# Eight-column sums for the first norm, key sides ahead of query sides, last rows by halves

## The chip, the cores and the metric

The kernel runs on the 8 cores of one Trainium2 chip. Every core runs the same program on its own data, without talking to the others. The metric is device time in microseconds (us) of the slowest core. Engines: PE (TensorE, matrix products), DVE (VectorE), ACT (ScalarE), POOL (GpSimd), SP (SyncE, which issues most DMAs). Each engine works through its own instructions in order; semaphores order them against each other.

## The reference

Batch 1, 1024 tokens, model width 1024, fp32. What is computed:

```python
c_act = silu(c)
# layer 0: gated linear recurrence; layer 1: sliding-window attention
sh1, sc1, g1, sh2, sc2, g2 = split(c_act @ ada_w[l] + ada_b[l], 6)
h = rmsnorm(x, norm_mix[l]) * (1 + sc1) + sh1
y = mixer(h)                    # layer 0: q, forget gate f, value i, output gate g from h @ w_in
x = x + g1 * y
h = rmsnorm(x, norm_mlp[l]) * (1 + sc2) + sh2
x = x + g2 * (relu(h @ mlp_w1[l]) ** 2 @ mlp_w2[l])
# after layer 0: shared keys and values of the attention; at the end:
return rmsnorm(x, final_norm)
```

with `rmsnorm(x, gain) = x / sqrt(mean(x*x) + 1e-6) * gain`. In the recurrence, S_t = diag(f_t) S_{t-1} + k_t v_t^T and o_t = S_t^T q_t, for 8 heads of 128.

## The kernel before

Each core answers for 128 tokens of the output. It computes the first norm, the gates f and the values i of layer 0 for all 1024 tokens up to its own (the state needs them), and everything else for its own 128 tokens and a halo of 64. Weights stream in as units of 512 KB: ACT rounds a unit to `w_hi`, DVE writes the rest as `w_lo`, and PE makes three products of rounded halves (hi x hi, lo x hi, hi x lo) in place of one in fp32. `hi_upto` and `lo_upto` issue these splits at fixed places of ACT's and DVE's programs. All order is written out by hand.

The stages that matter here, in the order in which they run:

- *Start.* SP issues x in eight tiles of 512 KB (`x_all`), with the broadcast `c` (`cact`) after the sixth, then `vecs`, and 16 tiles of the first modulation (`first_ada`) with four weight units and `consts` among them. ACT squares each tile (line 557), DVE adds them in pairs (line 945), and PE multiplies each pair by a matrix of ones, two products of 512 columns, so that the sums stand in every partition of banks 0 and 1. Before the last square, ACT takes the sigmoid of c, and DVE makes `c_act`.
- *First norm.* ACT: `Ln`, `Exp`, `Copy` (lines 563 to 567) on 128x1024. DVE: `refine`, three operations of 128x1024 that improve 1/sqrt. Before that DVE has done `first_modulation(0)`, one weight unit and `first_modulation(1)` (two multiply-and-sum operations over `c_act` each, and two small ones).
- *First gates.* For each k of 8: DVE `scaled(k)` (line 948), ACT twice an Identity with gain and shift (`hf_all`, then the rounded `h`), DVE `first_lo` (the rest of h). PE (group 0 of the gates) waits for `h_ready`, and makes 24 products, three for each of eight token tiles, in eight banks. The first tile that is complete starts ACT on `Abs`, `Exp` (lines 593, 595), then `Ln` (line 603); DVE goes on from there to the keys' decays.
- *Queries.* 16 products for the own tokens' queries (tiles 0 to 7) and output gates (8 to 15), each followed on DVE by `both` (line 1019) and `lo_upto`. ACT fills `e_b`, the decays of 7 levels, with `decays`. Then `decay(0, ...)` in tiles 8 to 11 multiplies, level by level, the key side of `e_b` by `kT` and the query side by `qg` (line 1031). PE makes `scores` from them, and `merge` on DVE (lines 1065, 1071) writes them through masks to `a_own` and `a_halo`. `decay(1, ...)` runs between the merges of group 0, and gate tiles 14 and 15 too.
- *Last layer.* `wide` makes the two wide products (the output projection `so` and the second MLP matrix `m2`) into banks 0 and 1. `stream1` (lines 1278 to 1287) multiplies by the gate row, adds to `xt`, and sums the squares. ACT adds epsilon, POOL raises to -1/2, DVE scales. After `m2` that is the final norm with `fin`, and SP writes the output.

Lines named in what follows: 460 to 485 are SP's DMAs, 538 is `w_hi`, 887 `w_lo`, 894 the multiply-and-sum of the modulations, 430 `first_lo`, 1204 `diagonal`, 523 POOL's power, 848 ACT's step before it, 1294 and 1320 the scaling after it. All products of PE show line 1326 (the helper `mm`). Transposes show 1599.

## Time and profile before

| | |
|---|---|
| median of two runs | 766.92 us (764.81 and 769.03) |
| the profiled execution | 764.36 us |
| span of the slowest core in it (core 2) | 762.3 us |
| spans of the eight cores | 753.4 to 762.3 us |
| HBM read | 165.35 MB, 218 GB/s over the span |

The page and the views show core 2. A row of the timeline gives start, duration, engine, line, operation and what it wrote and read; the bracket is how long the engine idled before, and what ended that.
### The profile page before, as it was taken

What the parts mean: (1) busy time and instruction counts of PE and PEld (TensorE: products, weight loads), DVE (VectorE), ACT (ScalarE), POOL (GpSimd) and SP (SyncE); (2) the same over time, 40 slices, a digit from 0 to 9 for tenths busy, and PEclk for the clock granted to TensorE, in tenths of its full rate; (3) what the DMA queues carried; (4) which work ended last, traced back from release to release, by engine and by line L of the source; (5) the groups of instructions that cost most, each with busy time, mean ns of one, the idle gap of its engine ahead of it and who ended that gap; (6) DMA issues with size and microseconds to landing.
All of it is one profiled execution on the core that took longest, in us unless ns stands there. A gap on an engine that the chain in (4) does not pass through costs nothing.

```text
span 762.3 us, 9602 instructions; the slowest of 8 cores (753.4 to 762.3 us)
## 1 busy us (share of the span) xinstructions
PE 663.2 (87%) x3528; PEld 568.0 (75%) x3528; DVE 576.5 (76%) x918; ACT 404.5 (53%) x602; POOL 60.2 (8%) x112
## 2 busy tenths in 40 slices
PE   3289688999999989888877999999979788799995
PEld 1068556788777879777777999999978576688774
DVE  1898269796988775796577999898676836789885
ACT  4664662133461168622555666655555835778671
POOL 0010002322213210000000000010010000000000
PEclk9779999999999999999987999999989958789998
DMA  8987075999779997330124576799863873599830
GB/s 258 337 299 238 10 217 153 329 338 320 255 243 311 341 298 244 136 111 29 42 75 147 182 228 227 241 303 333 273 203 111 267 257 138 164 311 333 296 110 28
DMA packets 45486, 166.50 MB, mean 218 GB/s; under 512 B 4944, under 2 KB 5072, under 8 KB 45440
## 3 DMA queue, kind: packets, MB, share of 16 engines
q1 hardware_dynamic: 31280, 114.24, 46.3%
q0 software_dynamic: 14160, 51.65, 20.8%
q8 instruction: 28, 0.46, 0.3%
q14 instruction: 18, 0.15, 0.1%
HBM read 165.35 MB, written 0.52 MB: 218 GB/s over the span
## 4 chain that ended last, share of the span: by engine, by line
PE 47%; issue 32%; DVE 11%; DMA 4%; ACT 4%; SPq 1%; POOL 1%; DVEq 0%; POOLq 0%; ACTq 0%
PE bank L1326 47%; DMA raw<-in_weights 3%; DVE w_lo L887 2%; DVE e_b L1031 2%; DVE ada_raw L894 1%; DMA ada_raw<-in_ada 1%; DVE bank L995 1%; SPq L460 1%; DVE a_own L1065 1%; DVE lf_ring L991 0%; ACT w_hi L538 0%; ACT L603 0%; DVE x_all L948 0%; DVE ada_h L894 0%; DVE a_halo L1071 0%
## 5 line engine op out<-in xcount | busy, mean ns | idle before, releaser
L887 DVE TENSOR_TENSOR w_lo<-raw,w_hi 128x1024 fp32r<-128x1024 f32 x176 | 211.2, 1220 | 36.6 <-ACT w_hi L538 35.3
L1326 PE MATMUL bank<-w_hi,h 128*128 128x512 f32 x640 | 205.8, 404 | 18.2 <-DVE h L430 14.3
L538 ACT ACTIVATE w_hi<-raw 128x1024 fp32r<-128x1024 f32 x176 | 184.4, 1056 | 53.4 <-PE bank L1326 32.9
L1326 PEld LDWEIGHTS bank<-w_hi,h 128*128 128x128 f32 x640 | 121.9, 193 | 47.2 <-issue 18.3
L1326 PE MATMUL bank<-w_lo,h 128*128 128x512 f32 x320 | 127.5, 399 | 0.0
L1326 PE MATMUL bank<-hl,w_hi 128*128 128x384 f32 x288 | 87.8, 375 | 9.2 <-DVE hl L1144 9.2
L894 DVE CUSTOM_DVE_ANT_0 ada_raw<-ada_raw,cact 128x1024 f32<-128x1024 f32 x57 | 68.7, 1222 | 17.6 <-DMA ada_raw<-in_ada 17.3
L1326 PE MATMUL bank<-hl,w_lo 128*128 128x192 f32 x288 | 74.5, 259 | 0.0
L1326 PE MATMUL bank<-hid,w_hi 128*128 128x384 f32 x256 | 72.9, 359 | 0.0
L1326 PEld LDWEIGHTS bank<-w_lo,h 128*128 128x128 f32 x320 | 61.6, 193 | 13.7
L1326 PEld LDWEIGHTS bank<-hl,w_hi 128*128 128x128 f32 x288 | 55.9, 194 | 11.3 <-issue 9.8
L1326 PE MATMUL bank<-hid,w_lo 128*128 128x192 f32 x256 | 64.1, 250 | 0.0
L1326 PEld LDWEIGHTS bank<-hl,w_lo 128*128 128x128 f32 x288 | 57.3, 199 | 0.0
L894 DVE CUSTOM_DVE_ANT_0 raw<-raw,cact 128x1024 f32<-128x1024 f32 x42 | 50.7, 1222 | 7.3 <-DMA raw<-in_ada 7.0
L653 ACT ACTIVATE t_b<-bank 128x192 f32<-128x192 f32 x68 | 22.4, 329 | 62.7 <-PE bank L1326 62.7
L508 POOL DMA_DIRECT2D ada_raw<-in_ada x54 | 29.2, 541 | 287.1 <-DVE ada_sum L894 287.1
L1326 PEld LDWEIGHTS bank<-hid,w_lo 128*128 128x128 f32 x256 | 48.9, 191 | 0.0
L1326 PEld LDWEIGHTS bank<-hid,w_hi 128*128 128x128 f32 x256 | 48.0, 187 | 0.0
L1326 PE MATMUL bank<-h,w_hi 128*128 128x384 f32 x128 | 40.8, 382 | 6.1 <-ACT spans L683 3.2
L1326 PE MATMUL bank<-w_hi,hid 128*128 128x512 f32 x128 | 39.9, 393 | 2.7 <-DVE w_lo L887 2.7
L642 ACT ACTIVATE v_ring<-bank 128x512 f32<-128x512 f32 x12 | 7.1, 596 | 63.6 <-PE bank L1326 63.6
L1326 PE MATMUL bank<-h,w_lo 128*128 128x192 f32 x128 | 33.4, 261 | 0.0
(238 smaller groups left out, 1038.7 us busy)
## 6 DMA issues: line engine op xcount, KB each, us to landing
raw<-in_weights SPq DMA_DIRECT2D x176, 512.0 KB, 5.9
ada_raw<-in_ada POOLq DMA_DIRECT2D x54, 512.0 KB, 7.8
raw<-in_ada POOLq DMA_DIRECT2D x42, 512.0 KB, 7.9
x_all<-in_xT SPq DMA_DIRECT2D x8, 512.0 KB, 10.1
ada_h<-in_ada SPq DMA_DIRECT2D x8, 512.0 KB, 17.7
raw_h<-in_weights SPq DMA_DIRECT2D x1, 2560.0 KB, 14.0
ada_raw<-in_ada SPq DMA_DIRECT2D x3, 512.0 KB, 18.1
ada_raw<-in_weights SPq DMA_DIRECT2D x1, 1536.0 KB, 18.3
```

Source lines behind the costliest of these rows:

```text
L460: eng.dma_start(x_all[:, k, :], xT[k]).then_inc(x_in[k], 16)
L508: eng.dma_start(ada_place(t), ada[t]).then_inc(ada_in[ada_slot(t)], 16)
L538: eng.activation(w_hi[:, v % SPLIT, :], raw_place(v), ACT.Copy).then_inc(hi_done, 1)
L642: eng.activation(value_tile(n, gc), value_bank(g, n), ACT.Copy).then_inc(v_done, 1)
L653: eng.activation(t_b[:, i % 2, :], product_bank(i)[:, OWN:2 * OWN], ACT.Copy).then_inc(pa_t, 1)
L887: eng.tensor_tensor(w_lo[:, v % SPLIT, :], raw_place(v), w_hi[:, v % SPLIT, :].bitcast(f32), ALU.subtract).then_inc(lo_done, 1)
L894: eng.tensor_tensor_reduce(out=ada_place(a), in0=ada_place(a), in1=cact[:, 0, :], scale=1.0, scalar=0.0, op0=ALU.mult, op1=ALU.add, accum_ ...
L995: eng.tensor_tensor(gate_bank(g, n), gate_bank(g, n), f, ALU.subtract).then_inc(lnk_done, 1)
L1031: ins = eng.tensor_tensor(spans4[:, :, :, side, :], spans4[:, :, :, side, :], src[:, :, :, side, :], ALU.mult)
L1065: eng.copy_predicated(a_own[:, m, :], mask_own(j).rearrange("p (o n) -> p o n", o=1) .broadcast_to([P, 4, P]), heads4(bank[so % 4], P)).th ...
L1326: return eng.matmul(o, a, b, start=start, stop=stop, skip_group_check=loose)
```

## The change

1. *Sums.* The pair sums of squares become the stationary operand, 128 tokens at a time, against one column of ones: eight products of one column for each pair, into eight columns of bank 0, a token to a partition. ACT scales these 128x8 numbers and adds epsilon; POOL raises them to -1/2; DVE multiplies the identity by them (`diag8`, 128x1024); PE multiplies ones by `diag8`, so that the factor of each token stands in every partition of banks 6 and 7. `Ln`, `Exp`, `Copy` and `refine` are gone. `scaled(0)` reads the banks themselves, the others a copy that ACT makes after the first h.
2. *Order at the start.* `cbc` is the first DMA, `consts` stands in front of the first modulation tile, the sigmoid is ACT's first operation. ACT writes the rounded h before the full one. DVE does the first modulation behind the diagonals, the second behind `scaled(0)` and `lo_upto(0)`, and then one scaling and one modulation for each k. PE starts the first gates with hi x hi for eight tiles as soon as the rounded h of k = 0 stands, then hi x lo, then lo x hi.
3. *Key sides.* The products with `kT` are split off (`decayed_k`): group 0's run behind query tiles 5, 6 and 7, group 1's behind gate tiles 12 and 13. `decay` keeps the query sides.
4. *Halves.* `wide` signals each bank. `stream1` multiplies and adds by halves of 512; the final scaling multiplies by `fin` while POOL works, and the output leaves in two halves.

```diff
+            eng.dma_start(cact[:, 0, :], cbc_in).then_inc(tables_in, 16)
             for k in range(KT):
                 eng.dma_start(x_all[:, k, :], xT[k]).then_inc(x_in[k], 16)
...
-                if a == 6:
+                if a == 0:
                     eng.dma_start(consts[:, :], consts_in).then_inc(const_in, 16)
...
+            for c in range(2):
+                half = slice(c * BANK, (c + 1) * BANK)
+                eng.wait_ge(f_step, 5 + c)
+                eng.dma_start(out[:, half], y1[:, half]).then_inc(out_done, 16)
...
+            eng.wait_ge(ms_done, 1)
+            eng.wait_ge(set_done, 2)
+            eng.tensor_tensor(inv8, inv8, halves, ALU.pow).then_inc(set_done, 1)
...
+            eng.wait_ge(tables_in, 16)
+            eng.activation(hf_all[:, 0, :], cact[:, 0, :], ACT.Sigmoid).then_inc(c_sig, 1)
             for k in range(KT):
...
-            eng.activation(rb_all[:, :], banks2[0][:, :], ACT.Ln, bias=eps[:, :], scale=1.0 / D).then_inc(ms_done, 1)
-            eng.activation(rb_all[:, :], rb_all[:, :], ACT.Exp, scale=-0.5).then_inc(ms_done, 1)
-            eng.activation(hf_all[:, 1, :], rb_all[:, :], ACT.Copy, scale=-0.5 / D).then_inc(ms_done, 1)
+            eng.activation(inv8, bank[0][:, 0:TILES], ACT.Identity, bias=eps[:, :], scale=1.0 / D).then_inc(ms_done, 1)
+            hi_upto(0)
...
+                if k == 0:
+                    eng.wait_ge(sums_done, 2)
+                    eng.activation(rb_all[:, :], banks2[3][:, :], ACT.Copy).then_inc(rb_done, 1)
...
+            eng.wait_ge(const_in, 16)
+            eng.wait_ge(set_done, 3)
+            eng.tensor_tensor(diag8[:, :, :], ident.rearrange("p (o n) -> p o n", o=1).broadcast_to([P, TILES, P]),
+                              inv8.rearrange("p (k o) -> p k o", o=1).broadcast_to([P, TILES, P]), ALU.mult)\
+               .then_inc(diag_done, 1)
             eng.wait_ge(c_done, 1)
             eng.wait_ge(cols_in, 16)
             first_modulation(0)
+            eng.wait_ge(sums_done, 2)
+            scaled(0)
             lo_upto(0)
             first_modulation(1)
-            refine(banks2[0][:, :], D, rb_all[:, :], hf_all[:, 1, :], sq_all[:, 0, :], (ms_done, 2), rb_done, 0, (ms_done, 3))
-            eng.wait_ge(rb_done, 3)
-            scaled(0)
-            scaled(1)
             for k in range(KT):
+                first_lo(eng, k)
+                if k + 1 < KT:
+                    scaled(k + 1)
+                if k % 2 and k < KT - 1:
+                    lo_upto((k + 1) // 2)
                 if k + 2 < KT:
                     first_modulation(k + 2)
...
+                if i in (5, 6, 7):
+                    decayed_k(0, ((0, 1, 2), (3, 4), (5, 6))[i - 5])
             for i in range(HEADS, HEADS + GATES_FIRST):
...
+                else:
+                    decayed_k(1, ((0, 1, 2, 3), (4, 5, 6))[i - HEADS - 4])
...
+                for c in range(2):
+                    half = slice(c * BANK, (c + 1) * BANK)
+                    eng.wait_ge(y_ready, 2 * r + c + 1)
+                    eng.tensor_tensor(y1[:, half], bank[c], rows[:, half], ALU.mult).then_inc(y_step, 1)
+                    if c:
+                        add_half(r, 0)
+                add_half(r, 1)
...
+            eng.tensor_tensor(xt[:, :], xt[:, :], fin[:, :], ALU.mult).then_inc(y_step, 1)
             eng.wait_ge(fr_done, 2)
+            eng.wait_ge(y_step, 9)
+            for c in range(2):
+                half = slice(c * BANK, (c + 1) * BANK)
+                eng.tensor_scalar(y1[:, half], xt[:, half], stat[:, 5, 0:1], None, ALU.mult).then_inc(f_step, 1)
...
-                for c in range(2):
-                    ins = mm(bank[c], ones_m[:, :], square_place(2 * k)[:, c * BANK:(c + 1) * BANK], k == 0, k == KT // 2 - 1)
+                for j in range(TILES):
+                    ins = mm(bank[0][:, j:j + 1], square_place(2 * k)[:, j * P:(j + 1) * P], ones_m[:, 0:1],
+                             k == 0 and j == 0, k == KT // 2 - 1, True)
                 ins.then_inc(sq_used if k < KT // 2 - 1 else sums_done, 1)
+            eng.wait_ge(diag_done, 1)
+            for c in range(2):
+                ins = mm(bank[6 + c], ones_m[:, :], diag8[:, 4 * c:4 * c + 4, :].rearrange("p j n -> p (j n)"), True, True)
+            ins.then_inc(sums_done, 1)
```

## Rows read from the trace of the kernel before

**Rows 1.** The page, busy time: us, share of the span, instructions.
```profile
PE 663.2 (87%) x3528; PEld 568.0 (75%) x3528; DVE 576.5 (76%) x918; ACT 404.5 (53%) x602; POOL 60.2 (8%) x112
```

**Rows 2.** Chain of waits in order of time: start us, us, what.
```profile
41.55 41.75 PE bank L1326 x171
...
119.93 150.44 PE bank L1326 x692
...
347.77 20.89 PE bank L1326 x172
```

**Rows 3.** Timeline, 0 to 60 us: start us, us, engine, line, operation.
```profile
9.98 1.06 ACT L557 ACTIVATE rb_all<-x_all 128x1024 f32<-128x1024 f32 x1 [0.24 <-DMA x_all<-in_xT]
...
11.14 3.75 PE L1326 MATMUL bank<-sq_all,ones_m 128*128 128x512 f32 x4 [11.14 <-DVE sq_all L945]
...
18.31 1.98 PE L1326 MATMUL bank<-sq_all,ones_m 128*128 128x512 f32 x4 [0.83 <-DVE sq_all L945]
...
21.19 1.04 ACT L557 ACTIVATE hf_all<-x_all 128x1024 f32<-128x1024 f32 x1
...
23.73 3.47 PE L1326 MATMUL bank<-rb_all,ones_m 128*128 128x512 f32 x4 [3.43 <-DVE rb_all L945]
...
24.74 0.34 PEld L1326 LDWEIGHTS bank<-rb_all,ones_m 128*128 128x128 f32 x1 [0.52 <-issue]
...
42.50 1.22 DVE L894 CUSTOM_DVE_ANT_0 ada_h<-ada_h,cact 128x1024 f32<-128x1024 f32 x1
...
45.18 1.23 DVE L430 TENSOR_TENSOR h<-hf_all,h 128x1024 fp32r<-128x1024 f32 x1
...
46.32 1.22 DVE L948 TENSOR_TENSOR x_all<-x_all,rb_all 128x1024 f32<-128x1024 f32 x1
...
47.46 1.22 DVE L887 TENSOR_TENSOR w_lo<-raw,w_hi 128x1024 fp32r<-128x1024 f32 x1
```

**Rows 4.** The tile x_all, its transfers: issue durations, first and last issue; landing times.
```profile
L460 SPq DMA_DIRECT2D x_all<-in_xT x8: 381/636/1017, 0.7 to 6.0; - x8
...
DMA to landing us min/median/max: 5.3/10.1/13.3
```

**Rows 5.** PE's windows with small products (busy, instructions, granted clock, DMA); their timeline.
```profile
354.40:358.00 3.60, 3.60 (x34) 1.00 0.00 0
627.10:630.70 3.60, 3.60 (x17) 0.50 0.00 0
...
627.09 3.68 PE L1326 MATMUL bank<-va,pT 128*128 128x64 f32 x16 [1.16 <-ACT pT L821]
```

**Rows 6.** POOL's groups by line, form and shape: busy us, mean ns.
```profile
L523 POOL TENSOR_TENSOR stat<-stat,minus_half 128x1 f32<-128x1 f32 x2 | 1.7, 856 | 192.0 <-ACT stat L848 192.0
```

**Rows 7.** Timeline, 78 to 121 us: ACT at the first table change of the gates.
```profile
87.39 0.63 ACT L595 ACTIVATE lf_ring<-lf_ring 128x512 f32<-128x512 f32 x1
...
88.04 1.28 ACT L603 ACT_TABLE_LOAD   x1
...
89.34 1.33 ACT L603 ACTIVATE lf<-lf,ones_m 128x512 f32<-128x512 f32 x2
```

**Rows 8.** The tile e_b (duration ns min/median/max), PE's waits, DVE's timeline from 310 us.
```profile
L1031 DVE TENSOR_TENSOR e_b<-e_b,kT x26: 278/411/426, 313.0 to 342.3; 128x256 f32<-128x256 f32 x14, 128x128 f32<-128x128 f32 x12
...
PE bank L1326 <- DVE a_halo L1071: 6.7, 4, 3.6
...
310.83 0.36 DVE L1019 TENSOR_TENSOR qg<-bank,t_b 128x192 f32<-128x192 f32 x1 [3.39 <-ACT t_b L653]
```

**Rows 9.** Timeline of the last-layer scaling at 649 us, and from 753 us to the end.
```profile
649.65 0.75 DVE L1294 TENSOR_SCALAR xn<-xt,stat 128x1024 f32<-128x1024 f32 x1 [0.53 <-POOL stat L523]
...
753.16 1.22 DVE L1282 TENSOR_TENSOR y<-bank,rows 128x1024 f32<-128x1024 f32 x1 [4.42 <-PE bank L1326]
...
756.94 0.29 ACT L848 ACTIVATE stat<-stat,eps 128x1 f32<-128x1 f32 x1 [9.46 <-DVE stat L1286]
...
757.97 1.29 DVE L1320 SCALAR_TENSOR_TENSOR y<-xt,stat,fin 128x1024 f32<-128x1024 f32 x1 [1.06 <-issue]
```

95 lines of the change are left out of this document (52 added, 43 removed).

## The prediction

> **What bounds the kernel now.** I read the page's busy shares first [rows 1]: PE is busy 87% of the span, DVE 76%. Averages don't place this change, so I read the chain of waits in order of time next [rows 2]. It falls into stretches. Up to 25.5 us it follows DMAs. From there to 41.55 it alternates between ACT and DVE: the norm's `Ln`, `Exp`, three refinement steps, `scaled`, a modulation, `first_lo`. From 41.55 to 83.3 PE bounds, until the first gate tile is ready. Up to 119.9 it goes through ACT, DVE and one weight transfer, then PE until 306, DVE from 313 to 347.7 (decays and merges), then mostly PE. The end, after the last product, is DVE, ACT, POOL, DVE and a DMA [rows 9]. The change touches the start, the decays and the two `stream1` calls, and each edit is priced on its stretch. In between nothing waits for an absolute time: SyncE's weight transfers wait for `lo_done`, so they move with the work, and I carry a gain or loss through one for one.
>
> **1. The sums, S.** Call S the moment when the squares' sums stand in PSUM. Before, the last four PE instructions of 512 columns run from 23.73 for 3.47 us [rows 3], so S = 27.2. In the new kernel:
> - `cbc` goes ahead of the eight x tiles. The bytes up to the last tile stay the same, so it lands when it did: issued at 6.0, the longest landing 13.3 us [rows 4], so 19.35. The sigmoid and its table load no longer stand in front of the eighth square, which started at 21.19 [rows 3]. The first tiles land one transfer later: tile 1 where tile 2 was, whose square started at 9.98 as it landed. So the first pair is squared and added by 9.98 + 1.06 + 1.23 = 12.3.
> - Each of four pairs costs PE eight fp32 products, each with a weight load of its own. A product is two instructions here (x4 for two `mm` calls), so 16 a pair. No row has one column. The nearest are 64 columns with new weights each: sixteen in 3.68 us, 0.23 each, at a granted clock of 0.50 (1.2 GHz). At 1.00 (2.4 GHz), 34 small ones fill 3.60 us, 0.11 each [rows 5]. A pair then costs 3.7 or 1.8 us.
> - At 0.11 the last tile's arrival rules: 19.35 + 1.06 + 1.23 + 1.8, with handovers 23.7. At 0.23 PE is full from 12.3 on, and the squares' buffers wait for it: 27.1. Before, the first four instructions took 3.75 us and those at 18.31 1.98 [rows 3], so both paces occur in this stretch; I take the middle, S = 25.4.
>
> **2. From S to the first gate product.** ACT's Identity 0.29 [rows 9], POOL's power 0.86 (mean for one column [rows 6]; it took 0.55 and 1.16), diagonals 1.22 like any DVE product of this size, three handovers of 0.09: 2.65. Two broadcast products: 3.47 as before, so the broadcast stands at S + 6.15. DVE does `first_modulation(0)` (2.68, from 42.50 to 45.18 [rows 3]) under that. `scaled(0)` 1.22 ends at S + 7.4, the ACT half of h takes another 1.24, first product at S + 8.7. Before, it was at 41.55, S + 14.35. That looks like 5.6 us.
>
> **3. But DVE becomes the bound of this stretch.** Before, three modulations and two scalings were done when PE started; now one of each. From the broadcast to the end of `first_lo(6)` DVE does `scaled(0)` 1.22, seven modulations of 2.68, and four `w_lo`, seven `first_lo` and six scalings of 1.14 each (spacings of [rows 3]): 1.22 + 18.8 + 19.4 = 39.4, so S + 45.55. PE then has step 6 (24 products: 192 in the 43.5 us of eight steps at full clock, 5.45) and the first tile of step 7 (0.68): S + 51.7. PE alone, 41.77 us from S + 8.7, would give S + 50.5. So DVE decides by 1.2 us, spread over waits of some 0.6 us. Before, the same event is at 83.3, S + 56.1. With S = 25.4 it comes at 77.1: **minus 6.2 us** (S = 23.7: 7.9; S = 27.1: 4.5). `consts` ahead of the modulations' transfers costs each one place, 1.3 us. DVE needs the first at S + 2.65 only, some 4 us later than before, when it came right behind the squares, so this costs nothing; without that slack 1.3.
>
> **4. The table load that comes back.** The gates' first `Exp` (line 595) found the norm's table. Now the last table is Sigmoid's, so a load of 1.28 falls between the first `Abs` and the first `Exp`, at the head of ACT's chain to the logarithms. The load starts when the engine comes to it: 0.02 us after the `Exp` before it ended [rows 7]. **Plus 1.3 us.** Bounds: 0, if one table holds both, and 2.7, twice the load. "ScalarE: Activation LUTs", section "What ACT_TABLE_LOAD costs", of the Trainium skill counts a switch at about 2.66 us, drain included; by that the time would be 1.4 us more. The rows here show 1.3 in all.
>
> **5. Key sides.** For four heads, 13 products with kT, 0.34 or 0.20 by spacing (26 in the trace, median 0.41 with overlap [rows 8]), are 3.6 us. The first group's go to query tiles 5 to 7, where PE bounds and DVE has gaps; behind tile 7 it waits 3.39 us for ACT [rows 8]. Each tile's `lo_upto` precedes them; behind them come only `log_f_lo(7)` and `both`, which PE asks for one tile later. Cost nothing, since PE's query tiles hide it; without that cover, 3.6. The second group's go to tiles 12 and 13, still in front of the merges: DVE reaches the first merge at the same 329.1, and the merge loop is 3.6 shorter. PE waits 6.7 us in total for `a_halo` there [rows 8], so it can take most: **minus 3.5 us** (bounds 0 and 3.9).
>
> **6. Last rows by halves.** Bank 0 is complete one block of three products, 0.68 us, before bank 1. Multiplying its half early leaves three half operations behind the last product (0.63 each, half of 1.22 [rows 9] and a handover) where two whole ones stood: 1.9 for 2.5, minus 0.6 at each `stream1`. At the end, the product with `fin` (1.22) runs beside ACT and POOL (1.07 from the sum to DVE's restart) and outlasts them by 0.2; then two `tensor_scalar` halves of 0.42 (0.75 for a whole one [rows 9]) replace 1.29, and the first output half leaves 0.4 earlier. So the second call gives 0.6 and 0.25 to 0.7; I take 1.0. Together **minus 1.6 us** (bounds 1.0 and 2.0).
>
> Sum: -6.2 + 1.3 - 3.5 - 1.6 = -10.0. The profiled execution took 764.36 us, so 754.4. The median shown, 766.92, is 2.6 us above it; I add about half: **755.6 us**.
>
> **Rivals.**
> - *Column products at 0.11 us throughout.* S = 23.7: 1.7 us more gained, 753.9; without the table load 752.6. For it: PE's instructions at 18.31 ran fast. Against: the first ones didn't. Chance 0.2. The page "TensorE: Matmul & The Clock Gate", section "LDWEIGHTS (loading the stationary operand)", of the Trainium skill gives a weight load as its columns / 1.2 ns, 107 ns for 128; that is this case by estimate, while the row at clock 0.50 shows twice that.
> - *Weight loads that nothing hides.* With one column there is no product to load behind, and a load alone is 0.34 us (24.74 [rows 3]). Four pairs are 64 x 0.34 = 21.8 us, S = 34.1: 8.7 us worse than forecast, 764.3. Chance 0.13.
> - *Slower than before: load and product in series.* At 0.34 + 0.23 = 0.57 us a piece S = 48.8 and the time is 779. This mechanism decides from S = 35.4 on (10.0 later than forecast, the whole sum), a pitch of 0.36. Against: no row of small products shows over 0.23. Chance 0.04.
> - *The key sides don't matter*, because PE's scores bound the merges once DVE is faster: 759.1. Against: PE idles in four places there. Chance 0.1.
> - *The early start brings little*: PE waits at each step for DVE and its clock stays at 0.50 longer; one step of 24 products at that clock costs up to 5.4 us more: 761. Against: waits of 0.6 us. Chance 0.08.
>
> **How the numbers follow.** The forecast has 0.45, the rest as above. Its own range is 752 to 760. The range of 8 in 10 goes from 750 (fast sums, no table load, best tail, an execution as fast as the profiled one) to 765, which takes in the unhidden weight loads. Faster by over 2% means under 751.6: only the good ends together, 0.12. Slower by over 2%, above 782.3: 0.02. Within 2%: 0.86. About 2% is what a measurement of this kernel can tell from no change.
>
> **What would show it.** Right: sums complete near 25.4, a pitch of 0.11 to 0.23 us in the column products, the first gate product near 34, PE waits of about half a microsecond for `h` between steps 0 and 6, the first `Abs` near 77 with a table load behind it, decays entered 4.9 us earlier and the second group's merges 8.4 us earlier, the last DVE operation 0.9 us closer to the last product. Wrong: a pitch over 0.3 us, a power over 2 us, long DVE waits between the modulations, or merges that start later than 329.1 less the shift.

## The result and the profile after

| | before | after |
|---|---|---|
| median | 768.30 us (10 runs) | 760.62 us (11 runs) |
| the profiled execution | 764.36 us | 757.65 us |
| span of the slowest core in it | 762.3 us (core 2) | 755.8 us (core 7) |
| mean span of the eight cores | 758.3 us | 749.8 us |

The ratio of the times is 0.9876 [0.9849, 0.9903], so the change takes 1.2% off. The forecast was 755.6 us; in its own terms it asked for -10.0 of 764.36, a ratio of 0.987. The total agrees. Not all of its parts do, and the parts are what the rest of this text is about.

In some executions, of the kernel before too (medians of 778 to 801 us on other chips), the cores of a die were slower than the rest at a lower granted clock, so the ratio leaves these executions out, and the experiments are judged by milestones of the timelines, late ones on the other cores alone. Since single cores differ by several microseconds in any case, milestones are means over the eight cores, each read from the core's own timeline. S is the start of ACT's read of the sums; the gate tile is the first `Abs`; kT is ACT's first write of `kT`; the first and the fifth merge are DVE's writes of `a_own`; last row is the first multiplication of the last `stream1`.

| us | S | first gate product | first gate tile | first `Ln` | kT | first merge | fifth merge | last row | DVE's end |
|---|---|---|---|---|---|---|---|---|---|
| before | 27.94 | 41.55 | 83.40 | 89.42 | 272.63 | 329.54 | 346.97 | 749.14 | 755.23 |
| after | 26.38 | 36.25 | 79.72 | 87.03 | 269.70 | 326.70 | 340.56 | 740.82 | 747.05 |
| gain | 1.56 | 5.30 | 3.68 | 2.39 | 2.93 | 2.84 | 6.41 | 8.32 | 8.18 |

A last row that comes 8.32 us earlier holds a shift of its own: in the new kernel this multiplication starts 0.57 us before the last product has ended, in the kernel before it started as that product ended.

The new start, in the timeline of core 7 (start us, us, engine, line, operation; in brackets the idle time before and what ended it). It answers to [rows 3]:

```profile
12.27 3.55 PE L1359 MATMUL bank<-ones_m,sq_all 128*128 128x1 f32 x16 [12.27 <-DVE sq_all L949]
...
24.41 3.58 PE L1359 MATMUL bank<-ones_m,rb_all 128*128 128x1 f32 x16
28.08 0.27 ACT L567 ACTIVATE stat<-bank,eps 128x8 f32<-128x8 f32 x1 [4.99 <-PE bank L1359]
...
28.43 1.65 POOL L500 TENSOR_TENSOR stat<-stat 128x8 f32<-128x8 f32 x1 [27.39 <-ACT stat L567]
30.19 1.23 DVE L959 TENSOR_TENSOR diag<-consts,stat 128x1024 f32<-128x1024 f32 x1 [5.83 <-POOL stat L500]
...
31.47 3.78 PE L1359 MATMUL bank<-diag,ones_m 128*128 128x512 f32 x4 [3.48 <-DVE diag L959]
...
35.29 1.22 DVE L954 TENSOR_TENSOR x_all<-x_all,bank 128x1024 f32<-128x1024 f32 x1 [1.19 <-PE bank L1359]
...
36.60 1.24 ACT L576 ACTIVATE h<-x_all,modv,gain 128x1024 fp32r<-128x1024 f32 x1 [7.31 <-DVE x_all L954]
...
37.99 3.75 PE L1359 MATMUL bank<-w_hi,h 128*128 128x512 f32 x8 [2.74 <-ACT h L576]
```

Sixteen instructions of one column take 3.55 us, from the first pair to the last: 0.222 us each, the slow end of the forecast's bounds. The power of 128x8 takes 1.65 us, where a column of 128x1 had taken 0.55 and 1.16. The first eight gate products are 3.75 us long too.

PE's windows over this stretch on the same core (us, PE busy and instructions, granted clock, share and rate of the DMA) give the granted clock as 1.00 all along:

```profile
20.00:24.00 4.00, 4.00 (x20) 1.00 0.97 313
...
38.00:43.00 5.00, 5.00 (x12) 1.00 1.01 327
```

So at the start of this kernel the record of the clock can't be taken for the pace; the pitch of equal instructions must be read. It is not always blind: in the kernel before, core 2, the window 41 to 47 us with the first gate products at 0.43 us apart has 0.50, and in the new kernel core 3 has 0.73 from 38 to 43 us.

Whether DVE sets the pace of the first gates is read from when each step of PE starts. A step is the 24 products of one k, and it may start when DVE's `first_lo` (L432) has written its rest of h. On core 0:

```profile
36.59 3.75 PE L1359 MATMUL bank<-w_hi,h 128*128 128x512 f32 x8 [2.74 <-ACT h L576]
...
43.81 1.23 DVE L432 TENSOR_TENSOR h<-hf_all,h 128x1024 fp32r<-128x1024 f32 x1
45.09 0.73 PE L1359 MATMUL bank<-w_hi,h 128*128 128x512 f32 x2 [0.22 <-DVE h L432]
...
60.97 1.23 DVE L432 TENSOR_TENSOR h<-hf_all,h 128x1024 fp32r<-128x1024 f32 x1
62.25 0.73 PE L1359 MATMUL bank<-w_hi,h 128*128 128x512 f32 x2
```

The first row is the first gate product. Step 1 starts 0.05 us behind the end of its `first_lo`, and so does step 4. Counted from the first gate product, step 1 starts at 8.50 us on all eight cores, step 2 at 14.60, step 4 at 25.66 (six cores) and step 6 at 36.72 (five cores), each 0.05 behind its `first_lo`; on the other cores PE comes up to 0.5 us later. The same four numbers stand on every core of the experiments below, except in order_only, which has the old start, and in the two with fillers.

The same core's timeline at the first gates, against [rows 7]. The table load stands where it was forecast:

```profile
81.62 0.60 ACT L598 ACTIVATE lf<-bank 128x512 f32<-128x512 f32 x1 [3.37 <-PE bank L1359]
82.24 1.28 ACT L600 ACT_TABLE_LOAD   x1
83.53 0.63 ACT L600 ACTIVATE lf<-lf 128x512 f32<-128x512 f32 x1
```

And its end, against [rows 9]:

```profile
746.83 1.30 DVE L1311 TENSOR_TENSOR y<-bank,rows 128x512 f32<-128x512 f32 x2 [3.81 <-PE bank L1359]
747.01 0.39 PE L1359 MATMUL bank<-w_lo,hid 128*128 128x512 f32 x1
748.05 1.28 DVE L1303 TENSOR_TENSOR xt<-xt,y 128x512 f32<-128x512 f32 x2
749.37 1.23 DVE L1316 CUSTOM_DVE_ANT_0 xn<-xt 128x1024 f32<-128x1024 f32 x1
...
750.52 1.22 DVE L1349 TENSOR_TENSOR xt<-xt,fin 128x1024 f32<-128x1024 f32 x1
750.64 0.29 ACT L853 ACTIVATE stat<-stat,eps 128x1 f32<-128x1 f32 x1 [8.87 <-DVE stat L1316]
751.01 1.14 POOL L531 TENSOR_TENSOR stat<-stat,minus_half 128x1 f32<-128x1 f32 x1 [104.37 <-ACT stat L853]
752.18 0.88 DVE L1354 TENSOR_SCALAR y<-xt,stat 128x512 f32<-128x512 f32 x2 [0.44 <-POOL stat L531]
```

### The profile page after: what moved, and what is told of

Its sections match the earlier page's. It is cut to its first block, busy times and chain, and to the rows that moved or that the text cites. A ratio compares the mean times of both kernels' runs of the same rounds, so it can differ in the third digit from the quotient of the medians.

```text
span 755.8 us, 9715 instructions; the slowest of 8 cores (742.1 to 755.8 us)
## 1 busy us (share of the span) xinstructions
PE 672.2 (89%) x3580; PEld 581.3 (77%) x3580; DVE 575.2 (76%) x922; ACT 400.4 (53%) x598; POOL 61.6 (8%) x114
## 4 chain that ended last, share of the span: by engine, by line
PE 50%; issue 32%; DVE 10%; ACT 4%; DMA 3%; POOL 1%; SPq 0%; POOLq 0%; DVEq 0%; ACTq 0%
PE bank L1359 50%; DVE w_lo L892 2%; DMA x_all<-in_xT 2%; DVE e_b L1043 1%; DMA ada_raw<-in_ada 1%; DVE ada_h L899 1%; DVE ada_raw L899 1%; DVE a_own L1083 1%; DVE h L432 0%; DVE x_all L954 0%; ACT w_hi L546 0%; DVE s_o L1071 0%; DVE qg L1029 0%; DVE a_halo L1089 0%; POOL pT L524 0%
```

## The experiments

The milestones, means over the eight cores (a number in brackets says of how many, where it is fewer; a field is empty where nothing hangs on it). Up to the first gate tile, warm_exp, keys_back and fin_behind have the code of the new kernel, so their rows show how far single executions differ: 78.93 to 79.72 at the tile, 52.9 to 53.3 from S to it.

| us | S | first gate product | first gate tile | first `Ln` | kT | first to fifth merge |
|---|---|---|---|---|---|---|
| before | 27.94 | 41.55 | 83.40 | 89.42 | 272.63 | 17.43 |
| after | 26.38 | 36.25 | 79.72 | 87.03 | 269.70 | 13.86 |
| order_only | 27.53 | 41.16 | 82.79 (6) | 88.81 (6) | 271.30 (6) | 17.42 |
| cols64 | 26.12 | 36.00 | 79.18 | 86.47 | 268.52 | 13.85 |
| cols128 | 24.00 | 33.50 | 76.68 | 83.98 | 266.88 | 13.87 |
| warm_exp | 26.30 | 36.10 | 79.27 | 85.30 | 267.19 | 13.84 |
| pe_fill | 26.60 | 35.40 | 79.03 | 86.33 | 267.97 | 13.86 |
| sqrt_dve | 26.31 | 34.73 | 77.91 | 83.93 | 266.73 | 13.86 |
| sqrt_fill | 26.23 | 34.07 | 77.48 | 83.50 | 265.31 | |
| long_norm | 24.36 | 34.93 | 78.12 | 84.14 | 267.18 (6) | 13.86 |
| long_plain | 24.06 | 30.59 | 73.78 | 79.80 | 262.44 | |
| long_plain_timed | 23.90 | 30.93 | 74.11 | 80.14 | 263.99 (6) | |
| keys_back | 25.97 | 35.75 | 78.93 | 86.23 | 268.57 | 17.42 |
| fin_behind | 26.04 | 35.78 | 78.95 | 86.25 | 268.97 | 13.85 |

### Where the sums' time goes

**order_only** is the kernel before with nothing but the new order of loads and of the sigmoid.

```diff
+            eng.dma_start(cact[:, 0, :], cbc_in).then_inc(tables_in, 16)
             for k in range(KT):
                 eng.dma_start(x_all[:, k, :], xT[k]).then_inc(x_in[k], 16)
-                if k == 5:
-                    eng.dma_start(cact[:, 0, :], cbc_in).then_inc(tables_in, 16)
...
+            eng.wait_ge(tables_in, 16)
+            eng.activation(hf_all[:, 0, :], cact[:, 0, :], ACT.Sigmoid).then_inc(c_sig, 1)
             for k in range(KT):
-                if k == KT - 1:
-                    eng.wait_ge(tables_in, 16)
-                    eng.activation(hf_all[:, 0, :], cact[:, 0, :], ACT.Sigmoid).then_inc(c_sig, 1)
...
```

> The kernel before with only the order of the start changed: cbc first, sigmoid of c first, its product first; the sums stay products of 512 columns, then Ln, Exp, Copy, refine. Question: how much of the 3.7 us by which the first gate tile is ready earlier in the changed kernel (mean of the cores 79.7 for 83.4) comes from the order, how much from the eight columns. Theory A (the order frees the last square, the columns then save the norm's long operations): the sums stand at about 26.3 as in the changed kernel, 1 to 1.5 us earlier than before (27.3), first gate product near 40.3, first tile near 82.1, time about 1.2 us under the kernel before. Rival (the columns' weight loads hold the squares back, and the old sums would be faster in the new order): sums at 24.5 to 25.5, first gate tile at 80.5 to 81.5.

PE's timeline, core 0:

```profile
10.60 3.75 PE L1323 MATMUL bank<-sq_all,ones_m 128*128 128x512 f32 x4 [10.60 <-DVE sq_all L942]
14.54 2.75 PE L1323 MATMUL bank<-rb_all,ones_m 128*128 128x512 f32 x4 [0.18 <-DVE rb_all L942]
17.77 1.98 PE L1323 MATMUL bank<-sq_all,ones_m 128*128 128x512 f32 x4 [0.48 <-DVE sq_all L942]
20.70 1.98 PE L1323 MATMUL bank<-rb_all,ones_m 128*128 128x512 f32 x4 [0.94 <-DVE rb_all L942]
```

The last product of the sums ends at 23.71 in the mean, where it ended at 27.34 before and at 26.28 in the new kernel. The order of the loads alone gives 3.6 us, and the eight columns give 2.6 of them back. Yet the first gate product came only 0.4 earlier: ACT's `hi_upto(0)` still stood in front of `Ln` and waited for its weight unit, and the table load followed it, so that `Ln` began at 27.5. So the rival's earlier sums came, and its early gate tile (80.5 to 81.5) didn't: 82.8 on the six cores that can be compared.

**cols64** and **cols128** make the column products 64 and 128 equal columns wide; the norm reads one of each. The diff is that of cols128; cols64 takes `ones_m[:, 0:64]` into bank 0 in the same way.

```diff
-                    ins = mm(bank[0][:, j:j + 1], square_place(2 * k)[:, j * P:(j + 1) * P], ones_m[:, 0:1],
-                             k == 0 and j == 0, k == KT // 2 - 1, True)
+                    ins = mm(bank[j // 4][:, P * (j % 4):P * (j % 4) + P], square_place(2 * k)[:, j * P:(j + 1) * P], ones_m[:, :],
+                             k == 0 and j % 4 == 0, k == KT // 2 - 1, True)
```

> The changed kernel with 64 equal columns in place of one in each product of the sums; the sum read is the same. Theory A (weight loads set the pitch of 0.22 us, and PE runs them at half its pace whatever it did before): pitch unchanged at 0.22 to 0.23, sums at 26.3 to 26.5 on the mean of the cores, no change in time. Rival (one column leaves the array idle, so the pace stays low; with 64 columns it rises as it did in the kernel before at 18.3 us): the third and fourth group at 0.11 to 0.13, sums at 24.5 to 25, first gate tile 1.5 us earlier or more.

> The new kernel with 128 equal columns in place of one in each product of the sums (128 columns of ones; the norm reads column 0 of each block), for the question why the column products stand 0.22 us apart. With 64 equal columns the pitch did not change (0.222 us), nor the sums (26.0). Theory A: the pitch belongs to a slow TensorE that this work never speeds up; products of 128 columns give it enough to do, the last two pairs come at 0.11 to 0.15 us an instruction (1.8 to 2.4 us a pair), and the sums stand at 24 to 25, which carries to the first gate product one for one. Rival: the pitch is what a weight load and a narrow product cost, whatever the engine's pace; the sums stand at 26 or later and nothing else moves.

PE's timeline of cols64, core 0, then that of cols128, core 0:

```profile
12.13 3.65 PE L1359 MATMUL bank<-ones_m,sq_all 128*128 128x64 f32 x16 [12.13 <-DVE sq_all L949]
...
22.67 3.62 PE L1359 MATMUL bank<-ones_m,rb_all 128*128 128x64 f32 x16
```

```profile
11.59 3.75 PE L1359 MATMUL bank<-ones_m,sq_all 128*128 128x128 f32 x16 [11.59 <-DVE sq_all L949]
15.14 2.82 PE L1359 MATMUL bank<-ones_m,rb_all 128*128 128x128 f32 x16
18.88 2.05 PE L1359 MATMUL bank<-ones_m,sq_all 128*128 128x128 f32 x16 [0.93 <-DVE sq_all L949]
21.44 2.05 PE L1359 MATMUL bank<-ones_m,rb_all 128*128 128x128 f32 x16 [0.51 <-DVE rb_all L949]
```

With 64 columns nothing changes, and the windows have the granted clock at 1.00 from 12 to 27 us. Yet 16 such products take 3.65 us here, as they took 3.68 at a granted clock of 0.50 [rows 5], and in that kernel's window at 1.00 the small products, of 64 and 128 columns with loads of their own, stood 0.11 apart. With 128 the last two pairs take 2.05 us each, on all eight cores: 0.128 us an instruction, although each now does 128 times as much. PE waits for DVE again, the sums stand 2.4 us earlier, and the first gate tile comes at 76.68, 3.0 earlier than in the new kernel. Theory A of cols128 is right, its rival wrong: the 0.222 us were the pace of a slow TensorE, at the lower of its two levels (1.2 GHz), and not the price of a load with a narrow product. So theory A of cols64 had the right numbers for a wrong reason. Why 128 columns bring the faster level here, and one or 64 don't, is not shown beyond these runs. The rule of the Trainium skill that the forecast weighed ("TensorE: Matmul & The Clock Gate", section "LDWEIGHTS (loading the stationary operand)", 107 ns for a load of 128 columns) fits the fast pairs, 128 ns with the product, and not the slow ones.

**pe_fill** adds products that nobody reads, `FILL_A` = 8 and `FILL_B` = 6, so that PE is less idle between sums and gates. A product is two instructions, so these are 16 and 12.

```diff
+            for i in range(FILL_A):
+                mm(bank[5][:, 0:P], ones_m[:, :], ones_m[:, :], True, True)
             eng.wait_ge(diag_done, 1)
             for c in range(2):
                 ins = mm(bank[6 + c], ones_m[:, :], diag8[:, 4 * c:4 * c + 4, :].rearrange("p j n -> p (j n)"), True, True)
             ins.then_inc(sums_done, 1)
+            for i in range(FILL_B):
+                mm(bank[5][:, 0:P], ones_m[:, :], ones_m[:, :], True, True)
```

> The new kernel, with 8 products of 128 columns (ones by ones, into a bank that nobody reads) ahead of PE's two broadcast products, and 6 behind them, so that PE is less idle between the sums and the gates. The fillers need no input, so they run while ACT, POOL and DVE make the diagonals. Theory A: the first gate products are slow (0.43 us apart, where later ones stand 0.23 apart) because PE was idle ahead of them; with the fillers the broadcast takes nearer 2.0 us than 3.78 and the first gate step runs at the faster pace, so that the first gate tile comes 2 to 4 us earlier than in the new kernel (79.7 less 2 to 4). Rival: the pace is not got back by so little work; the fillers delay the broadcast by at most 0.5 us and the first gate tile comes where it came, or 0.5 later. Rival 2: DVE bounds the stretch (39.4 us of its work from the broadcast on), so that a faster PE gains only what the broadcast itself gains, 1.8 at most.

PE's timeline with one row of DVE, core 4:

```profile
26.22 3.76 PE L1360 MATMUL bank<-ones_m 128*128 128x128 f32 x16
29.84 3.14 PE L1360 MATMUL bank<-diag,ones_m 128*128 128x512 f32 x4
32.82 1.50 PE L1360 MATMUL bank<-ones_m 128*128 128x128 f32 x12
35.72 2.06 PE L1360 MATMUL bank<-w_hi,h 128*128 128x512 f32 x8 [1.40 <-ACT h L577]
37.62 1.98 PE L1360 MATMUL bank<-w_lo,h 128*128 128x512 f32 x8
...
42.94 1.23 DVE L433 TENSOR_TENSOR h<-hf_all,h 128x1024 fp32r<-128x1024 f32 x1
44.22 0.73 PE L1360 MATMUL bank<-w_hi,h 128*128 128x512 f32 x2 [2.81 <-DVE h L433]
```

The fillers brought the fast pace: the first eight gate products take 2.06 us for 3.75 (on seven of the cores), the next eight 1.98. Then PE idles 2.81 us for `h`, and step 1 starts 8.50 us behind the first gate product, where it starts without fillers. So what PE gains in its first 16 products, 3.7 us from the first to the seventeenth where the new kernel took 5.3 to 6.6, is waited away, and on six of the cores step 1 is then slower, so that step 2 starts at 15.7 in place of 14.6: from the first gate product to the tile it takes 43.63 us, 43.18 in warm_exp, keys_back and fin_behind. That is rival 2, and it holds of the new kernel itself: DVE bounds the first gates there too. What is left is the shorter broadcast: S to the first gate product takes 8.80 us for 9.87. The first gate product comes 0.85 earlier, and the tile, at 79.03, no earlier than in keys_back or fin_behind. From the end of the broadcast, 32.98, to this core's first gate tile at 78.92 are 45.9 us. The forecast's sum for a DVE-bound stretch was 39.4 + 6.1 = 45.5.

### The short chain against the long one

**sqrt_dve** takes the power away from POOL: ACT makes the square root, DVE the reciprocal of eight columns, and Exp's table is fetched early.

```diff
-            eng.activation(inv8, bank[0][:, 0:TILES], ACT.Identity, bias=eps[:, :], scale=1.0 / D).then_inc(ms_done, 1)
+            eng.activation(inv8, bank[0][:, 0:TILES], ACT.Sqrt, bias=eps[:, :], scale=1.0 / D).then_inc(ms_done, 1)
...
+            eng.wait_ge(ms_done, 1)
+            eng.reciprocal(inv8, inv8).then_inc(set_done, 1)
```

> The new kernel without POOL's power: ACT takes the square root in place of Identity (its table fetched ahead, while PE sums), and DVE the reciprocal of the eight columns; a table fetch for Exp is asked for behind it, off the path, so the load at the gates' first Exp goes too. Theory A: the power (1.65 us on 128x8) and one change of engine leave the path: first gate product 1.3 to 1.6 us earlier than in the new kernel, and the first gate tile 1 to 1.6 us earlier; first Ln 1.3 us closer to the first gate tile; together 2.3 to 2.9 us at the gates. Rival: DVE bounds the gates and its modulation takes the slack, so that the first gate tile moves by under 0.5 and only the 1.3 us of the table are gained.

From S to the first gate product it takes 8.42 us, after 9.87: POOL's step cost 1.45 on the path. The first gate tile follows (1.81 earlier than in the new kernel, 1.0 to 1.4 earlier than in the three others with its start), so the rival, under 0.5, is out. Fillers on top (**sqrt_fill**, 4 and 8) give 0.66 more at the first product and 0.43 at the tile, as expected; its time, a median of 778.17 us (771.79 to 825.76) against 800.79 (793.76 to 836.79) for the kernel before on the same chip, spreads too much to settle a ratio.

> The kernel sqrt_dve (root by ScalarE, reciprocal of eight columns by DVE, Exp's table fetched early) with 4 filler products ahead of the broadcast and 8 behind it. Without fillers it had its first gate product at 34.73 and the first gate tile at 77.91; the fillers alone brought the new kernel 0.85 at the first product and 0.69 at the tile, where PE at full pace then waited 2.8 us for DVE. Theory A (both engines are near their bound): first gate product near 34.0, first gate tile near 77.4, against the kernel before 1.2 to 2.5% faster by its timing (ratio 0.975 to 0.988). Rival: the fillers now stand in front of the broadcast, because the diagonals are ready 1.5 us earlier, and give nothing or take up to 1 us.

**long_norm** keeps everything new but the sums: 512-column products, `Ln`, `Exp`, `Copy` and `refine` as before, with Ln's table fetched while PE sums, and `hi_upto(0)` behind the norm.

```diff
+            warm(ACT.Ln)
             eng.wait_ge(set_done, 2)
             eng.wait_ge(sums_done, 1)
-            eng.activation(inv8, bank[0][:, 0:TILES], ACT.Identity, bias=eps[:, :], scale=1.0 / D).then_inc(ms_done, 1)
+            eng.activation(rb_all[:, :], banks2[0][:, :], ACT.Ln, bias=eps[:, :], scale=1.0 / D).then_inc(ms_done, 1)
+            eng.wait_ge(ms_done, 1)
+            eng.activation(rb_all[:, :], rb_all[:, :], ACT.Exp, scale=-0.5).then_inc(ms_done, 1)
+            eng.wait_ge(ms_done, 2)
+            eng.activation(hf_all[:, 1, :], rb_all[:, :], ACT.Copy, scale=-0.5 / D).then_inc(ms_done, 1)
             hi_upto(0)
...
```

> The new kernel with the old first norm put back (sums by 512-column products on all partitions, Ln, Exp, Copy and three refinement steps on 128 by 1024), but with Ln's table fetched ahead of the sums and the first weights' high part made behind the norm, so that Ln starts as the sums stand; order of the loads, order of DVE's work, key sides and halves as in the new kernel; no table load at the gates' first Exp. Theory A: the eight columns' sums cost 2.6 us (26.3 against 23.7 measured with the old products in the new order of loads), nearly what their shorter chain saves. The first norm's chain of before took 14.35 us by forecast (13.6 measured) from the sums to the first gate product; from 23.7 this gives 37.3, and 36.2 if the new order of DVE's work takes a scaling and a modulation out of it (about 1.1 to 3.5 less), so the first gate product comes at 34 to 37 against 36.25, the first gate tile within 2 us of the new kernel's 79.7, and the first Ln 1.3 us closer to it. Rival: the short chain is the gain of the new start, and without it the first gate tile falls back to 82.8, where it stood with the new order of loads alone.

Its timeline, core 4:

```profile
21.85 1.98 PE L1352 MATMUL bank<-rb_all,ones_m 128*128 128x512 f32 x4 [1.25 <-DVE rb_all L947]
...
23.93 1.11 ACT L565 ACTIVATE rb_all<-bank,eps 128x1024 f32<-128x1024 f32 x1 [1.88 <-PE bank L1352]
...
33.93 3.75 PE L1352 MATMUL bank<-w_hi,h 128*128 128x512 f32 x8 [10.10 <-ACT h L578]
```

With the old norm the first gate product comes at 34.93, 1.3 us *earlier* than in the new kernel with its eight columns, the first gate tile 1.6 earlier (0.8 to 1.2 against the three others with that start), and the first `Ln` 2.9 earlier, since no table load falls in there. On the six cores that can be compared the lead stands at kT too, 267.2 for 269.7. The rival, a tile at 82.8, is out. The old chain is hardly longer once nothing else stands in it: 10.57 us against 9.87, for 13.6 in the kernel before. The difference of 3.0 is the new order of DVE's and ACT's work. So the gain of the new start is the order; the eight columns alone cost time, by their later sums (26.38 for 24.36). This is shown by milestones up to kT, not by a total time.

**long_plain** also leaves out the refinement and its Copy, so that the reciprocal root is less exact.

> The kernel long_norm (old first norm on 128 by 1024 in the new order of loads) without the three refinement steps of DVE and the Copy that feeds them: the reciprocal root is what ScalarE's Ln and Exp give, so it is less exact. It asks what the refinement costs at the start. In long_norm the chain from the sums to the first gate product is 10.6 us (24.36 to 34.93), and the refinement takes three DVE operations of 1.23, 3.8 with handovers. Theory A: PE is the bound behind it, so the first gate product comes 3.7 us earlier, near 31.2, and the first gate tile near 74.4. Rival: DVE bounds the gates, but it is freed of the same 3.8 us, so the tile comes 3.7 earlier all the same. Rival 2: the modulations' transfers or the weights' come too late for such a start and the first gate tile gains under 2.5 us; PE or DVE then waits for a DMA behind the first step.

First gate product at 30.59 (4.3 earlier than long_norm, where 3.7 was expected), first gate tile 73.78 (4.3 earlier), kT 262.4: nothing behind the start waits for a transfer, and rival 2 is out. PE waits 1.8 us for `h` in two places on core 0, and from the first gate product to the tile it takes 43.19 us again: the stretch is DVE's, as the rival had it. **long_plain_timed** is the same kernel in five rounds:

> The kernel long_plain once more, timed against the kernel before: the old first norm on 128 by 1024 in the new order of loads, Ln's table fetched ahead, and no refinement of the reciprocal root (less exact); key sides and halves as in the new kernel. Its milestones in the look at it were: first gate tile 73.8 (before 83.4), kT 262.4 (272.6), fifth merge 333.6 (347.0), so 13.4 us earlier there. Theory A: nothing behind the merges waits for absolute time, the lead is carried to the end and the halves add 0.5: 14 us less than the kernel before, a ratio of 0.982 (0.977 to 0.987), against 0.9876 for the new kernel. Rival: TensorE runs the same products against the same limit of clock whatever the start, so that the lead is partly given back behind the merges, and the ratio stays near the new kernel's, 0.986 to 0.990.

Its median was 785.98 us (770.98 to 819.79, 8 runs), that of the kernel before 800.63 (793.72 to 828.63, 11 runs). The quotient of the medians is 0.982, but with such a spread it doesn't separate theory A from the rival. The spans of single cores say a little more. Over all executions on this chip, a core had a mean granted clock of 0.935 or more 28 times in long_plain_timed, with a mean span of 740.7 us, and 8 times in the kernel before, with 751.6. So the lead of 10 us at kT seems to be there still at the end; this is no measurement of the ratio. Its milestones repeat those of the first run: first gate product 30.93, first gate tile 74.11, kT 264.0 on six cores (285.5 and 286.2 on cores 0 and 1).

### Table load, key sides, tail

**warm_exp** fetches Exp's table behind the last Identity of the first norm.

```diff
+            warm(ACT.Exp)
             for g in range(GROUPS):
```

> The changed kernel with a one-column Exp of ACT behind the last activation of the first norm, in the 3 us in which ACT waits for the first gate tile, so that the table load lies there. Theory A (the load of 1.28 us between the first Abs and the first Exp is on the path and costs its length): the first keys' logarithm and all that follows 1.3 us earlier relative to the first tile; time 1.3 us less. Rival (a transfer that ends later takes it up: from the first tile to the copies of kT the changed kernel lost only 0.75 us on the mean of the cores): 0.7 us or less.

ACT's timeline, core 7:

```profile
76.83 1.28 ACT L555 ACT_TABLE_LOAD   x1
...
79.76 0.60 ACT L598 ACTIVATE lf<-bank 128x512 f32<-128x512 f32 x1 [1.44 <-PE bank L1359]
80.39 0.63 ACT L600 ACTIVATE lf<-lf 128x512 f32<-128x512 f32 x1
```

From the first gate tile to the first `Ln` it takes 6.03 us again (before 6.02, after 7.30). The load costs 1.28 on the path, and asked for 3 us earlier it costs nothing. No later transfer takes the gain up: from the first gate tile to kT it takes 187.92 us for 189.98, so the rival is out. The run took 747.49 us, the lowest of the study; a part of that is its stretch from the merges to the last row, of which more below.

**keys_back** puts the key sides back into the decays.

```diff
-                    decay_level(g, j, QUERIES_ONLY)
+                    decay_level(g, j, slice(0, 2))
...
-                if i in (5, 6, 7):
-                    decayed_k(0, ((0, 1, 2), (3, 4), (5, 6))[i - 5])
...
-                else:
-                    decayed_k(1, ((0, 1, 2, 3), (4, 5, 6))[i - HEADS - 4])
```

> The new kernel with the key sides put back into the decays (13 products of DVE for each group, in front of the merges); all else as in the new kernel. Theory A: the 3.5 us of the second group's key sides fall back on the merge loop: first merge to fifth merge 17.4 us instead of 13.9, and the first group's key sides, which PE's query tiles no longer hide, make the entry of the first group's decays to the first merge longer by up to 3.6 us; the fifth merge comes 3.5 to 7.1 us later after the key projection. Rival: PE's scores bound the merge loop in any case, and the fifth merge stands where it stood. By A the run is 3.5 to 7 us above the new kernel's, by the rival within 1.

First to fifth merge: 17.42 us, before 17.43, after 13.86. So the two moves are worth 3.57 together, and each needs the other. From `dh`, DVE's first operation of the decays, to the first merge it takes 16.2 us in all three kernels, and DVE makes no pause there: the second group's 13 products stand where the first group's stood. These went in front of `dh`, where they cost nothing to be seen: from kT to `dh` it takes 40.8 us, 40.7 in keys_back and 40.7 before. So the first group's move makes the room, and the expectation that undoing it would lengthen the way from `dh` to the first merge missed. And the gain lasts: from kT to ACT's first write of `xt` it takes 308.9 us on cores 0, 1, 4 and 5 of keys_back and 305.3 in the new kernel, 309.7 before. The rival is out.

DVE's timeline in the merges, after, core 7: the second group's last key products before the first merge (13 of them in two blocks), and only query sides between merges.

```profile
328.33 1.50 DVE L1043 TENSOR_TENSOR e_b<-e_b,kT 128x256 f32<-128x256 f32 x5
329.74 0.73 DVE L1083 COPY_PREDICATED a_own<-masks,bank 128x512 f32<-128x512 uint8 x1
...
331.05 1.16 DVE L1043 TENSOR_TENSOR e_b<-e_b,qg 128x256 f32<-128x256 f32 x4
...
344.83 0.73 DVE L1083 COPY_PREDICATED a_own<-masks,bank 128x512 f32<-128x512 uint8 x1
```

Why DVE's 3.57 us count in full: from the first to the fifth merge DVE never pauses for more than 0.03 us, on any core of the three kernels, so its own program is the length of the loop. PE is the engine that waits. The forecast took this from PE's waits for `a_halo` alone, 6.7 us on core 2; over the cores they are 5.8 to 6.8 us before and 3.5 to 6.4 after.

**fin_behind** takes back the product with `fin` beside the power: the two last halves are `scalar_tensor_tensor` again.

```diff
-            eng.tensor_tensor(xt[:, :], xt[:, :], fin[:, :], ALU.mult).then_inc(y_step, 1)
...
-                eng.tensor_scalar(y1[:, half], xt[:, half], stat[:, 5, 0:1], None, ALU.mult).then_inc(f_step, 1)
+                eng.scalar_tensor_tensor(out=y1[:, half], in0=xt[:, half], scalar=stat[:, 5, 0:1], in1=fin[:, half],
+                                         op0=ALU.mult, op1=ALU.mult).then_inc(f_step, 1)
```

> The changed kernel with the product by fin back behind the power, in halves (scale and fin in one operation of 512), so that DVE is idle while POOL raises to the power. In the changed kernel POOL's last power took 1.14 us, before 0.55. Theory A (DVE's product with two inputs from SBUF slows POOL): POOL back to 0.55, DVE restarts 0.6 earlier, two halves of 0.65 each in place of 0.44; from the first last multiplication to the end of the last DVE operation 6.0 to 6.1 in place of 6.23. Rival (POOL's time varies by itself or with its place): power at 1.1 us, the stretch 6.6.

Its end, timeline of core 7:

```profile
740.90 0.54 POOL L531 TENSOR_TENSOR stat<-stat,minus_half 128x1 f32<-128x1 f32 x1 [103.68 <-ACT stat L853]
741.92 1.41 DVE L1352 SCALAR_TENSOR_TENSOR y<-xt,stat,fin 128x512 f32<-128x512 f32 x2 [1.43 <-POOL stat L531]
```

From the last row to DVE's end it takes 6.61 us, against 6.23 with the product beside the power. But from DVE's end to the end of the span, while the output leaves, it takes 2.49 against 2.79, so of the 0.38 that the move gains only 0.08 reach the end. Theory A is right on the power (0.54) and wrong on the stretch (6.0 to 6.1 expected). POOL's power takes 0.54 here and 1.14 in the new kernel, where DVE reads `xt` and `fin` beside it. In the kernel before it was 0.55 at the end, with DVE idle, and 1.16 at 648.40, with DVE's `w_lo` beside it. The Trainium skill says that GpSimd shares its SBUF interfaces with VectorE and contends with DVE instructions of two SBUF inputs ("GPSIMD Engine Reference", section "Specifications"); these rows agree. So the cover costs 0.6 us of what it hides. Why DVE restarts only 1.02 us after POOL's start in fin_behind, where it took 0.66 before [rows 9], stays open.

## Why the prediction was right, and where it was wrong

The total fits: the ratio of 0.9876 on the 766.92 us shown gives 757.4, inside the forecast's own range of 752 to 760; the median measured, 760.62, is 0.6 above it and inside the range of 8 in 10. But it fits partly by luck, since the parts come to less than forecast and something outside of them made up for it.

1. *The sums.* Forecast S = 25.4 against 27.2 (-1.8). The last product ends at 26.28 in the mean, from 27.34 (-1.1). The bounds held, 23.7 to 27.1; the choice of the middle missed. The step that failed is the reason for it, that both paces occur in this stretch: products of 512 columns made both, and the rows of those don't carry over to one column. One-column products take the slow pitch of 0.222 us in all four pairs on all cores. The rival of the fast pitch did not come in the kernel as written; cols128 reaches it. The two rivals with loads that nothing hides, at 0.34 and 0.57 us a piece, are out by the same 0.222.
2. *From the sums to the first gate product.* Forecast 8.7 us, measured 9.97 from the last product's end (9.87 from ACT's read on). The power was mis-sized, 1.65 for 0.86, because its price was read from 128x1; the broadcast took 3.78 for 3.47 on seven of the cores; handovers took the rest.
3. *DVE becomes the bound.* Forecast 43.0 us from the first gate product to the first gate tile, measured 43.47, and by the mechanism forecast. From the end of the broadcast to the end of `first_lo(6)` it takes 39.40 us on all eight cores, where the forecast added up 39.4. PE's steps 1, 2, 4 and 6 start 0.05 us behind DVE's `first_lo` (4 and 6 not on all cores), and a pair of steps costs DVE 11.06 us and PE 10.88. That PE's waits add up to only 0.3 us on core 7, 1.5 on core 3, doesn't speak against it: PE's slow first products fill the time that it would have waited, as pe_fill shows. On cores 4 to 7 PE itself took 0.5 to 0.8 us longer in the later steps, at a granted clock of 0.96 to 0.98 from 45 to 80 us, where cores 0 to 3 had 1.00; without that it is 43.18, as in warm_exp, keys_back and fin_behind. The forecast's waits of half a microsecond at each step were right in their sum rather than their place: up to 1.2 at step 1, 0.3 to 0.4 at step 2, hardly any behind. Together the start gained 3.68 us, not 6.2; of the 2.5 missing, 0.7 are the sums, 1.4 the chain of point 2 (14.21 us before, 9.97 now), 0.4 this stretch.
4. *Table load.* Forecast +1.3; 7.30 against 6.02 is +1.28, and warm_exp takes it away. The estimate from the Trainium skill's page ("ScalarE: Activation LUTs", section "What ACT_TABLE_LOAD costs", 2.66 us a switch) would have been 1.4 too high here: the row before the load ends 0.02 us ahead of it.
5. *Key sides.* Forecast -3.5; measured -3.57. Right, as was the cost of nothing for the first group, which is what makes the second group's move pay.
6. *Halves.* Forecast -1.6, measured -1.4. At the first `stream1` the way from the last product's end to the scaling takes 4.85 us for 5.51, the same on every core: -0.66 for -0.6. Core 2 before, with the scaling at 649.65 in [rows 9], then core 7 after:

```profile
643.75 0.39 PE L1326 MATMUL bank<-w_lo,o_hl 128*128 128x512 f32 x1
```

```profile
641.44 0.43 PE L1359 MATMUL bank<-w_lo,o_hl 128*128 128x512 f32 x1
646.73 0.75 DVE L1324 TENSOR_SCALAR xn<-xt,stat 128x1024 f32<-128x1024 f32 x1 [0.52 <-POOL stat L531]
```

At the end, from the last product's end to DVE's end, it takes 5.66 us after 6.13, and from there to the end of the span 2.79 after 3.08: -0.76 for -1.0. The halves in front of the sum of squares gave their 0.6. From there the way to DVE's end got 0.1 longer, not 0.25 shorter, because the power, slowed to 1.14, took what was to be gained.

What was found by these steps is -3.7 + 1.3 - 3.6 - 1.4 = -7.4, where the mean span fell by 8.5 and the ratio stands for 9.5 (7.4 to 11.6 by its interval). The rest, 1 to 2 us, I count as no effect of the change. The stretch from the fifth merge to the last row, where the kernels are alike but for the first `stream1`, takes 402.17 us before and 400.26 after, and in kernels with the same code there 398.72 (fin_behind) and 394.97 (warm_exp). It varies between executions by more than the rest that it has to explain. The parts of the forecast were too generous by 2.6 us, nearly all of it at the start, and the executions made good most of that.

## What to carry to other kernels

A chain is priced with what feeds it: the eight columns shortened the norm and lengthened the sums that they need, by more. Before replacing a computation, take away the waits and the order in front of it and look again; here the old norm in the new order has its first gate tile earlier than the new one. Which of two engines bounds a stretch is not read from the sum of the other's waits: look at when each step starts, and whether it starts right behind what releases it. Here that spacing stays at 8.50 us however fast PE was before. A duration is not to be carried from a shape of one column to one of eight, nor from an idle neighbour to a busy one.

## What the runs showed of the hardware

- 16 products of 1 or 64 columns, each with a weight load of its own, took 3.55 to 3.68 us in each of four successive pairs; 16 of 128 columns took 3.75 at first and 2.05 from the third pair on. Doing more made them faster. The first gate products behind the sums sped up too, once products of ones by ones filled the gap: 2.06 us for 3.75.
- The granted clock in the windows was 1.00 through all the sums of the new kernel, cols64 and cols128, and so didn't show their slow pace, though 16 products of 64 columns took there what they took at 0.50 elsewhere (3.65 and 3.68 us). After the fast pairs of cols128 it does show it: 0.50 from 34 to 37 us on core 2, at the first gate products.
- POOL's power on 128x1 takes 0.54 to 0.55 us alone and 1.14 to 1.16 beside a DVE operation with two operands in SBUF. On 128x8 it takes 1.65 with DVE idle. DVE's reciprocal takes 0.20 on 128x8 (26.57 in sqrt_dve, core 0).
- Between ACT's `Ln` and `Exp` of the first norm stands a table load of 1.28 us in the kernel before (29.10, core 2).
